# A hybrid decoder layer: constant rows of keys and queries written to SBUF once, instead of to the DRAM scratch for every pair

### What is the reference?

```python
def forgetting_attention(q, k, v, log_f):
    c = lax.cumsum(log_f, axis=1)                     # per head
    s = q_blk . k * scale + c[t] - c[s]               # causal, softmax, times v
def reference(x, ...):                                # x (4, 4096, 2048) float32
    h = rmsnorm(x, pre_mix_g)
    q_a, k_a, v_a, q_b, k_b, v_b, f_b = split(h @ w_in)
    o_a = swa_sink_attention(q_a, k_a, v_a, sinks)    # 16 heads, 2 kv heads, window 128
    o_b = forgetting_attention(q_b, k_b, v_b, log_sigmoid(f_b + b_forget))   # 16 heads of 64
    x = x + rmsnorm(concat(rmsnorm(o_a), rmsnorm(o_b)) @ w_out)
    u = causal_dwconv(rmsnorm(x) @ w_up)
    x = x + rmsnorm((gelu(gate) * val) @ w_down)
```

### What does the change do?

The scratch `k_d` and `q_d` holds only the 67 rows that differ (64 of the head, 3 of the gates). The 61 constant rows are no longer copied into it for every pair while the values are computed. GpSimd writes them into SBUF once: those of `Kb` and `qh` (twelve loads) when the last value job is done, since `Kb` lies where `hTx` was, and those of `qs` (eight loads) after the last job that uses weight buffer 1, in whose place `qs` now lies. The loads of keys and queries take 67 rows instead of 128; row order is queries' and keys' gates and ones exchanged to suit. `qs` has four places instead of three. TensorE waits for the twenty loads before attention.

```diff
--- before.py
+++ after.py
@@ -55,8 +55,8 @@
     ident_d = din("ident", [128, 128])
     tri_d = din("tri", [128, 128])
     al_d = din("al", [8, 128, 512])
-    kaug_d = din("kaug", [64, 8, 512])
-    qaug_d = din("qaug", [64, NQ])
+    kaug_d = din("kaug", [61, 8, 512])
+    qaug_d = din("qaug", [61, NQ])
     selm_d = din("selm", [128, 128])
     selh_d = din("selh", [128, 128])
     flag_d = din("flag", [128, 2])
@@ -65,9 +65,9 @@
     out = nc.dram_tensor("out", [T_OWN, D], F32, kind="ExternalOutput").ap()
 
 
-    k_d = scratch("k_d", [8, 8, 128, 2, 512], BF16)
+    k_d = scratch("k_d", [8, 8, 67, 2, 512], BF16)
     v_d = scratch("v_d", [8, 8, 128, 4, 192], BF16)
-    q_d = scratch("q_d", [8, 128, 2, NQ], BF16)
+    q_d = scratch("q_d", [8, 67, 2, NQ], BF16)
     qa_d = scratch("qa_d", [8, 128, NQ], BF16)
     ka_d = scratch("ka_d", [128, 8, 512], BF16)
     va_d = scratch("va_d", [8, 128, 4, 192], BF16)
@@ -171,9 +171,11 @@
             al.append(p.tile(f"al{i}", [128, 2, 256], F32))
             qh.append(p.tile(f"qh{i}", [128, 2, 8], BF16))
             qah.append(p.tile(f"qah{i}", [128, 2, 8], BF16))
-        qs = [p.tile(f"qs{i}", [128, 2, 512], BF16) for i in range(3)]
+
+        p.at = X0 + 65536
+        Pt = [p.tile(f"Pt{i}", [128, 2, 512], BF16) for i in range(4)]
+        qs = [p.tile(f"qs{i}", [128, 2, 512], BF16) for i in range(4)]
         qas = [p.tile(f"qas{i}", [128, 2, 512], BF16) for i in range(2)]
-        Pt = [p.tile(f"Pt{i}", [128, 2, 512], BF16) for i in range(4)]
         Ka = p.tile("Ka", [128, 4, 768], BF16)
         Va = p.tile("Va", [128, 4, 6, 192], BF16)
         eta = p.tile("eta", [128, 2, 512], F32)
@@ -226,8 +228,8 @@
 
 
         stage = sem("stage")
-        const_in, constc_in, g_in, wc_in, sp_st, sp_in, fill_st, c_st = (
-            sem(n) for n in ("const_in", "constc_in", "g_in", "wc_in", "sp_st", "sp_in", "fill_st", "c_st"))
+        const_in, constc_in, g_in, wc_in, sp_st, sp_in, c_st = (
+            sem(n) for n in ("const_in", "constc_in", "g_in", "wc_in", "sp_st", "sp_in", "c_st"))
         x_in = [sem(f"x_in{i}") for i in range(3)]
         w_in_s = [sem(f"w_in{i}") for i in range(3)]
         stg_st = [sem(f"stg_st{i}") for i in range(4)]
@@ -236,7 +238,7 @@
             sem(n) for n in ("pe_tr", "pe_mm", "act_n", "act_tr", "act_ev", "act_f", "dve_n", "dve_tr", "dve_ev",
                              "dve_hb", "dve_c"))
         kv_in = [[sem(f"kv_in{i}{j}") for j in range(4)] for i in range(2)]
-        q_in = [sem(f"q_in{i}") for i in range(3)]
+        q_in = [sem(f"q_in{i}") for i in range(4)]
         qa_in = [sem(f"qa_in{i}") for i in range(2)]
         pr_in = [sem(f"pr_in{i}") for i in range(2)]
         sw_in, pool_z, dve_bl = sem("sw_in"), sem("pool_z"), sem("dve_bl")
@@ -250,7 +252,7 @@
         wu_in = [sem(f"wu_in{i}") for i in range(3)]
         wd_in = [sem(f"wd_in{i}") for i in range(11)]
         ev_st = [[sem(f"ev_st{i}") for i in range(5)], [sem(f"ew_st{i}") for i in range(6)]]
-        pool_v, dve_neg = sem("pool_v"), sem("dve_neg")
+        pool_v, dve_neg, kc_in = sem("pool_v"), sem("dve_neg"), sem("kc_in")
         yl_in = [sem(f"yl_in{i}") for i in range(2)]
         x1l_in = [sem(f"x1l_in{i}") for i in range(2)]
         out_st = [sem(f"out_st{i}") for i in range(2)]
@@ -689,9 +691,9 @@
             if kind in "xd":
                 qi = 4 * m + i
                 if n == first_u[job_of(units[n])]:
-                    e.wait_ge(q_in[qi % 3], 16 * (qi // 3 + 1))
+                    e.wait_ge(q_in[i], 16 * (m + 1))
                     e.wait_ge(kv_in[m % 2][i], 32 * (m // 2 + 1))
-                q = qs[qi % 3]
+                q = qs[i]
                 c0 = b * 128 if kind == "d" else 0
                 for hd in range(2):
                     x = e.matmul(S[:, hd, c0:512], lhsT=Kb[m % 2][:, t, hd, b * 128:(b + 1) * 128], rhs=q[:, hd, c0:512],
@@ -764,6 +766,7 @@
 
         def pe_a(e):
             e.wait_ge(pool_z, 2)
+            e.wait_ge(kc_in, 16 * 20)
             for k, n in aseq:
                 pe_scores(e, n) if k == "S" else pe_values(e, n)
 
@@ -1375,8 +1378,6 @@
                 e.dma_start(out=W_p[w % 3][:], in_=w_in[w]).then_inc(w_in_s[w % 3], 16)
             for w in range(2):
                 load(w)
-            n_fill = 0
-            n_val = 0
             for a in prog_p:
                 if a == ("tr", 31):
 
@@ -1401,21 +1402,22 @@
                     e.drain().then_inc(pool_wo, 1)
                 elif a[0] == "job":
                     w = w_index(jobs[a[1]])
-                    if jobs[a[1]][0] == "v":
-
-                        if n_val % 4 == 0:
-                            m, hd = n_val // 8, n_val // 4 % 2
-                            e.wait_ge(pe_mm, a[1])
-                            for r0, r1_ in ((64, 67), (70, 128)):
-                                e.dma_start(out=k_d[m, :, r0:r1_, hd, :], in_=kaug_d[r0 - 64:r1_ - 64].rearrange(
-                                    "r t c -> t r c")).then_inc(fill_st, 16)
-                            e.dma_start(out=q_d[m, 67:128, hd, :], in_=qaug_d[3:64, :]).then_inc(fill_st, 16)
-                            n_fill += 3
-                        n_val += 1
                     if w is not None and a[1] == w_last[w] and w + 3 < 16:
                         e.wait_ge(pe_mm, a[1] + 1)
                         load(w + 3)
-            e.wait_ge(fill_st, 16 * n_fill)
+                    if a[1] == w_last[7]:
+
+                        for s in range(2):
+                            for hd in range(2):
+                                e.dma_start(out=Kb[s][0:3, :, hd, :], in_=kaug_d[0:3]).then_inc(kc_in, 16)
+                                e.dma_start(out=Kb[s][70:128, :, hd, :], in_=kaug_d[3:61]).then_inc(kc_in, 16)
+                                e.dma_start(out=qh[s][67:128, hd, :], in_=qaug_d[:, 0:8]).then_inc(kc_in, 16)
+                    if a[1] == w_last[13]:
+                        e.wait_ge(pe_mm, a[1] + 1)
+                        for i in range(4):
+                            for hd in range(2):
+                                e.dma_start(out=qs[i][67:128, hd, :],
+                                            in_=qaug_d[:, 8 + i * 512:8 + (i + 1) * 512]).then_inc(kc_in, 16)
 
         def pool_a_stage(e):
             for q in qas + qah:
@@ -1550,16 +1552,16 @@
                         e.wait_ge(dve_c, 2)
                         for q in range(3):
                             for hd in range(2):
-                                e.dma_start(out=k_d[:, :, 67 + q, hd, :].rearrange("m t c -> (m t) c"),
+                                e.dma_start(out=k_d[:, :, 64 + q, hd, :].rearrange("m t c -> (m t) c"),
                                             in_=c3[q][hd * 64:(hd + 1) * 64, :]).then_inc(c_st, 16)
-                                e.dma_start(out=q_d[:, 64 + q, hd, 8:NQ].rearrange("m (i c) -> m i c", c=512),
+                                e.dma_start(out=q_d[:, q, hd, 8:NQ].rearrange("m (i c) -> m i c", c=512),
                                             in_=n3[q][hd * 64:(hd + 1) * 64:2, :]).then_inc(c_st, 16)
                                 n_c += 2
                     elif j[0] == "c2":
                         e.wait_ge(dve_c, 3)
                         for q in range(3):
                             for hd in range(2):
-                                e.dma_start(out=q_d[:, 64 + q, hd, 0:8].rearrange("m (i c) -> m i c", c=2),
+                                e.dma_start(out=q_d[:, q, hd, 0:8].rearrange("m (i c) -> m i c", c=2),
                                             in_=nh6[hd * 64:(hd + 1) * 64:2, 2 * q:2 * q + 2]).then_inc(c_st, 16)
                                 n_c += 1
                     else:
@@ -1587,7 +1589,7 @@
                                         dst = k_d[j[1], j[2], 0:64, hd, :]
                                     else:
                                         c0 = QG[j[2]][0]
-                                        dst = q_d[j[1], 0:64, hd, c0:c0 + w]
+                                        dst = q_d[j[1], 3:67, hd, c0:c0 + w]
                                     e.dma_start(out=dst, in_=stg[s][hd * 64:(hd + 1) * 64, 0:w]).then_inc(stg_st[s], 16)
             e.wait_ge(pool_wo, 32)
             store_wo(31)
@@ -1605,12 +1607,12 @@
                     e.wait_ge(pe_v, last_v_of_pair[m - 2])
                     e.wait_ge(dve_m, max(n_mul[n] for n in n_mul if units[n][1] == m - 2))
                 for q in range(4):
-                    e.dma_start(out=Kb[m % 2][:, 2 * q:2 * q + 2, :, :], in_=k_d[m, 2 * q:2 * q + 2].rearrange(
+                    e.dma_start(out=Kb[m % 2][3:70, 2 * q:2 * q + 2, :, :], in_=k_d[m, 2 * q:2 * q + 2].rearrange(
                         "t r h c -> r t h c")).then_inc(kv_in[m % 2][q], 16)
                     e.dma_start(out=Vb[m % 2][:, 8 * q:8 * q + 8, :].rearrange("p (t b) c -> p t b c", b=4),
```

(24 more changed lines are left out.)

### Where does the old version spend its time?

The page is one execution under the profiler, slowest core; times in us unless marked ns, Lnnn a source line. Parts: engine busy times, 40 slices in busy tenths (PEclk is TensorE's granted clock), DMA queues, the critical chain, the costliest instruction groups (busy, mean ns, idle before and its releaser), DMA issues.

```text
span 3840.8 us, 63975 instructions; the slowest of 8 cores (3818.5 to 3840.8 us)
## 1 busy us (share of the span) xinstructions
PE 3592.2 (94%) x23138; PEld 2054.0 (53%) x23138; DVE 1794.1 (47%) x2869; ACT 1497.0 (39%) x2152; POOL 369.5 (10%) x358
## 2 busy tenths in 40 slices
PE   5999999896988898889999999999999999999996
PEld 3554786453444444454456666664446666665443
DVE  4531001015777777736566656650006876663014
ACT  5630000006888888825453333330004443331010
POOL 0000111540000000003220000000001110000002
PEclk9999999998999999989999999999999999999998
DMA  7642776754111111123363444435647764444567
GB/s 206 190 116 63 112 125 136 180 152 138 59 59 59 59 59 59 55 89 133 124 145 72 78 83 83 78 72 99 110 83 185 188 149 83 78 78 83 99 132 246
DMA packets 184657, 421.80 MB, mean 110 GB/s; under 512 B 63112, under 2 KB 115400, under 8 KB 158616
## 3 DMA queue, kind: packets, MB, share of 16 engines
q0 software_dynamic: 45776, 168.49, 26.0%
q1 hardware_dynamic: 138576, 249.21, 20.7%
HBM read 495.11 MB, written 102.94 MB: 156 GB/s over the span
## 4 chain that ended last, share of the span: by engine, by line
PE 69%; DMA 10%; DVE 6%; ACT 6%; issue 4%; DVEq 2%; POOLq 1%; SPq 1%; POOL 0%; ACTq 0%
PE bank L828 32%; PE bank L848 14%; PE bank L637 6%; DMA v_d<-vst 5%; PE bank L799 4%; ACT Pt L939 4%; PE bank L697 3%; DVE Rt L1165 3%; DMA wof<-w_out 2%; DVEq L1146 2%; PE bank L649 1%; DMA out<-yl 1%; POOLq L1400 1%; PE bank L740 1%; PE bank L741 1%
## 5 line engine op out<-in xcount | busy, mean ns | idle before, releaser
L828 PE MATMUL bank<-on,Wu 128*128 128x344 bf16 x8448 | 1236.5, 309 | 5.3 <-DVE yt L1302 5.3
L828 PEld LDWEIGHTS bank<-on,Wu 128*128 128x128 bf16 x8448 | 821.3, 97 | 419.4 <-issue 5.5
L939 ACT ACTIVATE Pt<-bank 128x1024 bf16<-128x1024 f32 (+3 forms) x640 | 584.8, 958 | 80.7 <-PE bank L697 51.9
L848 PE MATMUL bank<-Wd,aT 128*128 128x512 bf16 x2816 | 608.3, 379 | 0.8 <-DMA Wd<-w_down 0.8
L1015 ACT ACTIVATE yt<-bank,cbT_s,cwT_s 128x342 f32<-128x342 f32 x528 | 333.2, 636 | 694.9 <-PE bank L828 683.9
L1299 DVE SCALAR_TENSOR_TENSOR yt<-bank,cwT_s,yt 128x342 f32<-128x342 f32 x528 | 302.4, 573 | 350.4 <-ACT yt L1015 350.4
L848 PEld LDWEIGHTS bank<-Wd,aT 128*128 128x128 bf16 x2816 | 275.5, 98 | 333.1 <-issue 1.3
L697 PE MATMUL bank<-qs,Kb 128*128 128x512 bf16 (+3 forms) x1280 | 374.5, 369 | 59.1 <-ACT Pt L939 30.6
L1302 DVE SCALAR_TENSOR_TENSOR yt<-bank,cwT_s,yt 128x342 f32<-128x342 f32 x528 | 303.1, 574 | 40.6 <-issue 1.7
L1165 DVE RECIPROCAL Rt<-Rt 128x128 f32<-128x128 f32 (+1 forms) x264 | 245.9, 932 | 20.8 <-issue 1.7
L697 PEld LDWEIGHTS bank<-qs,Kb 128*128 128x128 bf16 x1280 | 102.7, 98 | 269.6 <-issue 236.8
(11 more groups left out here) (178 smaller groups left out, 3303.9 us busy)
## 6 DMA issues: line engine op xcount, KB each, us to landing
Wu<-w_up POOLq DMA_DIRECT2D x88, 1024.0 KB, 8.4
Wd<-w_down POOLq DMA_DIRECT2D x88, 512.0 KB, 6.2
xs<-xx SPq DMA_DIRECT2D x32, 1024.0 KB, 6.9
W<-w_in POOLq DMA_DIRECT2D x16, 1024.0 KB, 11.5
wof<-w_out SPq DMA_DIRECT2D x32, 512.0 KB, 5.5
Kb<-k_d SPq DMA_DIRECT2D x32, 512.0 KB, 6.0
xm<-xx SPq DMA_DIRECT2D x16, 1024.0 KB, 7.1
x_d<-mix SPq DMA_DIRECT2D x16, 1024.0 KB, 4.7
```

The costliest lines, as they stand in the source:

```text
L828: x = e.matmul(B[:, 0:344], lhsT=Wu[u % 3][:, c, part, :], rhs=on2[ps][:, c, g * 342:g * 342 + 344], start=(c == 0), stop=(c == 15))
L848: x = e.matmul(bank[:, tb, :], lhsT=aT[:, fc, c0:c0 + 128], rhs=Wd[wd_slot(p)][:, k, :], start=(fc == 0), stop=(fc == NFC - 1))
L939: e.activation(out=Pt[n % 4][:, :, c0:512], in_=S[:, :, c0:512], func=AF.Exp).then_inc(act_e, 1)
```

### How fast was the old version?

| | |
|---|---|
| time, median of 3 runs | 4160.39 us (3845.74 to 4291.25) |
| time of the profiled execution | 3842.41 us |
| span of its slowest core | 3840.8 us |
| PE busy | 3592.2 us (94%) |
| DVE, ACT, POOL busy | 1794.1, 1497.0, 369.5 us |
| DMA | 421.80 MB, 184657 packets |
| `k_d<-kaug` (58 rows), 16 issues on GpSimd's queue | 464.0 KB each, 7.3 us to landing |
| `k_d<-kaug` (3 rows), 16 issues | 24.0 KB each, 4.2 us |
| `q_d<-qaug`, 16 issues | 245.0 KB each, 11.7 us |
| `Kb<-k_d`, 32 issues on SyncE's queue | 512.0 KB each, 6.0 us |
| `v_d<-vst`, 128 issues | 96.0 KB each, 4.1 us |

### What did the forecast say?

TensorE was taken to bound the projection stage; -18 +14 +3 -5 = -6 us gave 3836 us from the profiled 3842.41, or 4154 from the median 4160.39, with a range of 3830 to 4290 us.

### Did it help?

Slower: a run takes 3.4% more time than it did.

The changed kernel is slower: the ratio of its time to that of the kernel before is 1.0339, 95% interval 1.0265 to 1.0414. The medians over all executions are 4090.9 us (3981.86 to 4353.12) against 4005.48 us; both contain executions in which one half of the chip ran at a lower clock, and the ratio leaves those out. The profiled executions took 3981.86 us against 3842.41.

A forecast was written before the change was run, and what follows sets the result against it.

The forecast's parts named there:

- the one on attention: Start of attention: loads bring half the key bytes, so 5 of TensorE's 9.3 us wait for queries come back.
- Values: expected 18 us back: Values stretch of the projection stage: without the fills competing with value stores, about 18 of 21 us come back.
- Queries: expected 14 us given back: Queries stretch: twelve constant loads take GpSimd about 35 us to issue before its first w_out product, losing 14 of 18 us.
- 3 more near the end: Near the end of the queries stretch: eight more constant loads cost perhaps 3 us.
- The way to the other side: Queries stretch: twelve loads hold GpSimd 60 us, not 35, adding 25 us, to 4179 us by median; slower overall: 0.04.
- The fourth place for queries: Query tiles in attention: a fourth place is worth nothing, since the wait for queries occurs only once.

### Why was the prediction wrong?

The prediction summed to -6 us, within 2%; the kernel became 3.4% slower (ratio 1.0339, 1.0265 to 1.0414). The median lies inside the stated range only because that range was opened to the spread of repeated executions, 3830 to 4290 us; it says nothing for the sum.

**The main cause is the number of rows in the loads of keys and queries.** A load of 67 rows is slow: it ran on one engine's share of the 16 DMA engines (0.07, 25 GB/s), and together with the load of values issued behind it, it held SyncE for about 12.4 us, where 128 rows and almost twice the bytes had let each be issued in about 0.5 us and had landed in 6.0 us. Attention issues its loads in one queue, so untouched loads behind them came late: TensorE waited 66.7 us for query tiles of the windowed heads and 42.3 us, before 9.3, for the second tile of queries, and the granted clock of the stretch fell from 0.97 to 0.92. Attention took 889.1 us instead of 780.8 and began 15.2 us later after the last query product: 123.5 of the 139.5 us. With the same rows at the same partitions loaded as 64 and 3, the share was 0.95, attention was back at 784.4 us and the kernel at a ratio of 1.0038 (1.0014 to 1.0062). In the kernel before, cutting the 128-row key loads into 67 and 61 gave 4262.55 us, into 64 and 64 it gave 3855.16 us and into 68 and 60 it gave 3855.97 us.

**The step that failed was the one on attention: "Attention starts with half the key bytes; of its 9.3 us for queries I take back 5."** It priced a transfer by its bytes, and it was the only term for that stage: the 780.8 us behind the first score were left as they were, without a reason. The bytes did fall, from 512.0 to 268.0 KB per load, and the price rose: 15.2 us more to the first score and 108.3 us more behind it, instead of 5 less. There was no load with such a row count on SyncE's queue in the trace of before, but one on GpSimd's hinted at it: the fills of 61 rows, 245.0 KB, took 11.7 us to landing, those of 464.0 KB 7.3 us, though the former stood in the queue behind the latter. The Trainium skill has the rule, in "DMA: Bandwidth & Descriptors", section "Why a DMA increments its semaphore by 16 and not by 1": the microcode that writes the descriptors looks at each access pattern's slowest dimension that is not 1 and "picks the largest k ≤ 16 that divides both of those dim sizes". That is 1 engine for 67 and for 61 rows, 16 for 64 and 128, 4 and 15 for 68 and 60, and the traces agree: shares of 0.07 for 67 rows and for 67 and 61, 0.75 for 68 and 60, 0.95 for 64 and 3. The loads with 67 rows moved 21 to 23 KB per us, whether the load was 268 KB (12.4 us) or 512 KB (22 to 24 us), and the view gives 25 GB/s, which is 23 GiB/s. The table at the head of the same page of the Trainium skill gives one engine about 27 GiB/s; the measured rate is somewhat below it.

**Values: expected 18 us back, measured 24.1.** Without the fills the stores of values landed in 1.9 us instead of 4.1 and TensorE's waits in that stretch, 16.4 us, vanished together with the time at the lower clock. The mechanism and the direction were right, the size a little small. The prediction let the values begin at 416 us; their first product starts at 374.25 us, and at 372.98 in the changed kernel, so 1.3 of the 24.1 us were gained before them.

**Queries: expected 14 us given back and 3 more near the end, measured 40.0.** The prediction said that the gain would be lost to GpSimd, held by twelve new loads, with SyncE's stores and then TensorE behind it, and that was right: 44.54 us of GpSimd, 34.09 us of TensorE. The size was not, and neither was the place. It allowed 35 us of issuing ahead of the first product for w_out. The issues took 12.2 us (597.86 to 610.06) and the first product ran at 612.57; it was the second that stood until the loads were through. The trace of before shows this order already, behind a load of `W`:

```profile
662.15 0.58 POOL L1375 DMA_DIRECT2D W<-w_in  x1 [0.73 <-DMA wof<-w_out]
662.77 1.57 POOL L1398 TENSOR_SCALAR wob<-wof,ggT_s 128x512 bf16<-128x512 f32 x1
672.86 1.56 POOL L1398 TENSOR_SCALAR wob<-wof,ggT_s 128x512 bf16<-128x512 f32 x1 [8.52 <-issue]
```

And it took the 7.3 us of a fill of 464 KB for the price of a constant load of 464 KB. The fill ran over 8 key tiles in its slowest dimension, the new load runs over 58 partitions. By the rule of the Trainium skill quoted above, to which the page names an exception for some direct copies on GpSimd's path, that would be 8 engines against 2; no trace counts the engines of either. With these loads cut into 48 and 10 rows (and 61 into 48 and 13) as well as the 67 into 64 and 3, the time from the last constant issue to the second product fell from 45 to 22 us, TensorE's wait there was 4.32 us and the kernel reached a ratio of 0.9986 (0.9964 to 1.0007). With the uncut twelve loads issued behind the last product for w_out instead, TensorE's long wait was gone too, but its first score came 42.9 us after the last query product.

That 0.9986 comes close to the -6 us, or 0.998, of the prediction is in part luck. In the kernel with both cuts the values ended 21.9 us earlier (598.78 us), the queries took 9.4 us more (257.1), and attention with its start gained nothing of the 5 us taken back for it (780.6 us, first score after 14.1).

**The way to the other side** was named as GpSimd held for 60 us instead of 35, for 25 us more. That happened almost as told: from the first constant load to the second product it was 61 us (597.86 to 658.67), and the queries stretch grew by 23 us more than the 17 forecast. Alone it would have made some 19 us of loss; it was the smaller term. The path that mattered, SyncE's queue in attention, was not among the ways considered. In the trace of before SyncE had spent 588 us of that stage waiting for TensorE, so nothing showed it as short of time.

**The fourth place for queries** was said to be worth nothing. No run isolates it. With the loads split into 64 and 3 rows TensorE waits for queries only once, at the start, for 10.0 us, as before for 9.3: nothing is seen of it.

What stays open: the profile gives the mean share of the 16 DMA engines, not which of them a transfer used, so 4 and 15 engines for 68 and 60 rows rest on the rule and on a share between the others. Why the issue of values is held 11 us, by the depth of a queue or otherwise, is not shown, only that it is held behind key loads of 67 rows and not behind those of 64. For GpSimd's constants the same cut changed the row counts and took away 12672 small packets, and no run separates the two.

### What carries over to other kernels?

Before a change trims the rows of a transfer, look at the row count and not at the bytes: 67 rows cost 123 us over eight pairs of heads here, 64 and 3 rows cost 4. Where a count has no large divisor up to 16, issue a multiple of 16 and the rest apart, or pad. When untouched loads become late and the DMA engines' share falls at the same time, look in the issuing engine's timeline for issues that have grown from half a microsecond to ten, and read the DMA share inside one of them: 0.07 is one engine of 16.

### What did the runs show of the hardware?

One transfer of poor row count blocks the whole queue of its issuer, not only its own tile: issues of 0.5 us became 11 us, and the mean share of the 16 DMA engines fell from 0.20 to 0.14 while the queue was full. Inside such an issue the share was 0.07 and the rate 25 GB/s; with 64 rows in place of 67 it was 0.95 and 246 GB/s. Moving a cut by one row, from 67 to 68, took 407 us from the time of the whole kernel. And a GpSimd product that stood behind twelve loads issued by GpSimd itself began only when their last work was done: 44.54 us of waiting, the last 11 of them at one engine's share.
